# Encoder layer on eight cores: weights cast into the ring and paced by units at the start, and the mixer's input from a transposed copy from block 5 on

**Profiler page.** One profiled execution on the slowest core, in us unless ns is written; L12 is line 12 of the kernel. 1 busy time (PEld: TensorE's weight loads), 2 busy tenths in 40 slices (PEclk: granted clock), 3 DMA queues, 4 the chain that ended last, 5 costly groups with the idle time before them and its releaser, 6 DMA issues.

```text
span 4805.3 us, 74157 instructions; the slowest of 8 cores (4793.5 to 4805.3 us)
## 1 busy us (share of the span) xinstructions
PE 4638.0 (97%) x26296; PEld 2277.1 (47%) x26296; DVE 2267.9 (47%) x3613; ACT 1364.2 (28%) x2113; POOL 552.0 (11%) x904
## 2 busy tenths in 40 slices
PE   4788999999999999999999999999999999999998
PEld 2343445454444445454545454545444444445443
DVE  4343545454545444444545454545454544445443
ACT  2322323232232323223222232322223222222211
POOL 2001010101111010101010101010101101010200
PEclk8999999999999999999999999999999999999999
DMA  9969954545545454545454545454554545445543
GB/s 205 158 142 212 196 195 146 189 155 176 175 160 171 162 182 158 170 168 181 151 186 148 191 138 188 150 192 149 183 164 170 173 158 181 157 163 172 186 159 128
DMA packets 181668, 815.34 MB, mean 170 GB/s; under 512 B 16320, under 2 KB 63040, under 8 KB 117184
## 3 DMA queue, kind: packets, MB, share of 16 engines
q1 hardware_dynamic: 102528, 664.31, 41.0%
q0 software_dynamic: 78784, 146.29, 13.6%
HBM read 797.43 MB, written 76.02 MB: 182 GB/s over the span
## 4 chain that ended last, share of the span: by engine, by line
PE 92%; DMA 3%; issue 1%; DVE 1%; ACT 1%; SPq 1%; another core or an unknown queue 1%; POOL 0%; DVEq 0%; ACTq 0%; POOLq 0%
PE ps L888 69%; PE ps L986 15%; PE ps L1003 3%; PE ps L1018 2%; PE ps L921 2%; DMA sb_ring<-s_win 1%; DMA sb_xin<-x 1%; DMA sb_xw<-x 1%; SPq L800 0%; ACT sb_pexp L1106 0%; DVE sb_pT L1270 0%; DMA y<-sb_xw 0%; DMA s_x<-sb_xw 0%; DMA sb_ring<-s_wout 0%
## 5 line engine op out<-in xcount | busy, mean ns | idle before, releaser
L888 PE MATMUL ps<-sb_mx,sb_ring 128*128 128x512 bf16 x6688 | 1495.4, 379 | 0.3 <-DVE sb_hT L1246 0.3
L888 PE MATMUL ps<-sb_xnT,sb_ring 128*128 128x512 bf16 (+1 forms) x6112 | 1370.3, 379 | 27.7 <-ACT sb_tmp L1089 21.0
L888 PEld LDWEIGHTS ps<-sb_mx,sb_ring 128*128 128x128 bf16 x6688 | 651.4, 98 | 722.9 <-issue 1.1
L888 PEld LDWEIGHTS ps<-sb_xnT,sb_ring 128*128 128x128 bf16 x6112 | 592.3, 98 | 731.3 <-issue 56.5
L986 PE MATMUL ps<-sb_ring,sb_hT 128*128 128x512 bf16 x3520 | 787.9, 379 | 0.0
L1099 ACT ACTIVATE sb_tmp<-ps 128x512 f32<-128x512 f32 x440 | 262.6, 597 | 948.6 <-PE ps L888 948.3
L986 PEld LDWEIGHTS ps<-sb_ring,sb_hT 128*128 128x128 bf16 x3520 | 340.7, 98 | 381.6 <-issue 1.4
L1240 DVE SCALAR_TENSOR_TENSOR sb_tmp<-sb_tmp,ps 128x512 f32<-128x512 f32 x440 | 302.5, 688 | 458.9 <-ACT sb_tmp L1099 458.3
L1217 DVE SCALAR_TENSOR_TENSOR sb_tmp<-sb_tmp,ps 128x512 f32<-128x512 f32 x320 | 219.6, 687 | 585.0 <-PE ps L888 556.3
L850 POOL TENSOR_SCALAR sb_st<-sb_st 128x1 f32<-128x1 f32 x244 | 54.6, 224 | 3419.7 <-ACT sb_xntm L1052 2629.0
L1089 ACT ACTIVATE sb_tmp<-ps,sb_bg 128x512 f32<-128x512 f32 x320 | 219.5, 687 | 664.8 <-PE ps L888 601.5
(11 more groups left out here) (98 smaller groups left out, 3079.8 us busy)
## 6 DMA issues: line engine op xcount, KB each, us to landing
sb_ring<-s_wfi SPq DMA_DIRECT2D x220, 1024.0 KB, 5.7
sb_ring<-s_win SPq DMA_DIRECT2D x200, 1024.0 KB, 7.6
sb_ring<-s_wfd SPq DMA_DIRECT2D x80, 768.0 KB, 4.3
sb_ring<-s_wfd SPq DMA_DIRECT2D x80, 640.0 KB, 4.0
sb_ring<-s_wbr SPq DMA_DIRECT2D x40, 1024.0 KB, 5.4
sb_ring<-s_wout SPq DMA_DIRECT2D x40, 1024.0 KB, 11.0
y<-sb_xw POOLq DMA_DIRECT2D x76, 512.0 KB, 6.7
sb_xw<-x POOLq DMA_DIRECT2D x72, 512.0 KB, 8.8
```

What stands on the lines that cost most here:

```text
L888: ins = handle.matmul(out_ap, l, m, start=(start and k == 0), stop=(stop and k == n - 1), skip_group_check=not (start and stop))
```

**Old kernel.**

| | us |
|---|---|
| median of 3 runs | 5045.54 |
| lowest, highest | 4804.95, 5148.9 |
| the profiled execution | 4806.97 |
| its span (slowest core) | 4805.3 |
| span of the fastest core | 4793.5 |
| TensorE busy | 4638.0 (97%) |
| VectorE busy | 2267.9 (47%) |
| ScalarE busy | 1364.2 (28%) |
| GpSimd busy | 552.0 (11%) |
| DMA moved | 815.34 MB, mean 170 GB/s |

**Task.**

```python
def mixer(xn, w_in, b_gate, rpb, conv_w, w_attn_branch, w_conv_branch, w_out):
    proj = jnp.einsum('bld,de->ble', xn, w_in)
    ...
    q, k, v, u, bg, cg, gl = jnp.split(proj, splits, axis=-1)
    a = neighbourhood_attention(q, k, v, rpb)                           # (B, L, D_ATTN)
    c = bg * short_conv(cg * u, conv_w)                                 # (B, L, D_CONV)
    gates = jax.nn.sigmoid(gl + b_gate)                                 # (B, L, 2*D_MODEL)
    g_a, g_c = jnp.split(gates, 2, axis=-1)
    merged = g_a * jnp.einsum('ble,ed->bld', a, w_attn_branch) + g_c * jnp.einsum('ble,ed->bld', c, w_conv_branch)
    return jnp.einsum('bld,de->ble', merged, w_out)
...
def trunk(x, ...):
    for i in range(DEPTH):
        x = x + mixer(rms_norm(x, norm_mix_g[i]), ...)
        x = x + swiglu(rms_norm(x, norm_ffn_g[i]), w_ffn_in[i], w_ffn_down[i])
    return rms_norm(x, norm_final_g)
```

**Modification.** The host now lays out each weight group as 8 x 128 x 512 in one piece. The first five groups are cast straight into the five ring buffers, used from there, and stored to the scratch later (`wstore`); further casts are issued one per six units of TensorE, and each waits for a unit that has ended. All 14 early rows get buffers of their own and are loaded at once; the identity and the small tables go before most of them; ScalarE copies the transposes of the first ten. `weave` can keep two attention chunks in flight (`behind=2`) instead of one, used for blocks 1 and 2. From block 5 on, a second copy of x, channels by tokens, is loaded during the merge of the block two before, into the feed-forward's buffer and the row buffer; it is scaled by a gain per partition and by the reciprocal norms, which are written to DRAM and read back as one row for all partitions. The token rows are still loaded for the sums of squares; their scaling and TensorE's transposes fall away. The load of `xw` is issued 10 units after the store instead of 5.

```diff
...
     def cast_upto(self, n):
         while self.cast < min(n, len(self.first_use)):
-            self.put("cast", self.first_use[self.cast])
+            self.put("cast", self.first_use[self.cast], self.turns - 2 if self.turns > 1 else None)
             self.cast += 1

     def wnext(self, expect, keep=0):
-        early = (4, 5, 6, 8, 8, 11, 11, 12, 12, 13)
         u = self.use
-        self.cast_upto(early[u] if u < len(early) else 14 + (u - len(early)) * 3 // 4)
         assert self.wseq[u] == expect, (self.wseq[u], expect)
-        while self.loaded < min(u - keep + NSLOT, len(self.wseq), self.cap):
+        while self.loaded < min(u - keep + NSLOT, len(self.wseq)):
             li = self.loaded
+            if li == NSLOT:
+                for k in range(NSLOT):
+                    self.put("wstore", k, self.wseq[k])
             self.cast_upto(self.first_use.index(self.wseq[li]) + 1)
             self.put("wload", li, self.wseq[li])
             self.loaded += 1
...
         t = self.turn()
+        self.cast_upto(NSLOT + 1 + self.turns // 6)
         self.at[name] = t
...
     def pre_norm(self, b, i, lag=2):
-        self.norm_tile("m", b, i, lag)
+        if b < XT0:
+            self.norm_tile("m", b, i, lag)
+            return
+        self.square("m", b, i)
+        v = self.at["norm", "m", b, i]
+        self.xin_free = ("sumsq", v + 1)
+        self.norm_scaled[v] = ("xt", 8 * (b - XT0 + 1))
+        self.later(lag, lambda: self.put("rsave", b, i, v))
+
+    def xt_load(self, b):
+        self.put("xtload", b, self.xin_free)
+        self.xin_free = ("xt", 8 * (b - XT0 + 1))
+
+    def xt_extras(self, b):
+        return [(0.35, lambda: self.xt_load(b))] if XT0 <= b < self.NBT else []
+
+    def xt_scales(self, b):
+        return [((lambda c=c: self.put("xtscale", b, c)), None) for c in range(8)]


...
     def trs(self, b):
+        if XT0 <= b < self.NBT:
+            return self.xt_scales(b)
         return [((lambda i=i: self.pre_tr(b, i)), None) for i in self.pre_tiles(b)]


     def build(self):
         NB, NBT = self.NB, self.NBT
-        self.cast_upto(4)
+        self.cast_upto(NSLOT)
         self.put("memsets")
         self.put("eload", 0)
+        self.put("ident")
         self.put("gmix")
-        self.put("eload", 1)
-        self.put("ident")
-        for n in range(2, 5):
+        for n in range(1, len(EARLY)):
             self.put("eload", n)
+        self.put("consts", ("rbias", "bg16", "cw", "cm", "cvt", "gmt"))
         kv = self.kv_units((0, 1, 2))
         for n in range(len(EARLY) + 2):
             if n < len(EARLY):
                 self.square("e", *EARLY[n])
             if 1 <= n <= len(EARLY):
                 self.scale("e", *EARLY[n - 1])
-                if n - 1 + 5 < len(EARLY):
-                    self.put("eload", n - 1 + 5)
             if 2 <= n < NE + 2:
                 self.pre_tr(*EARLY[n - 2])
             if n >= 8:
                 kv.pop(0)[1]()
-        self.cap = len(self.wseq)
+        self.put("clearq")
         for h in range(NH):
             self.put("hload", h)
-        self.put("consts")
-        hx = [(0.05 + 0.1 * h, lambda h=h: self.put("head", h)) for h in range(NH)]
-        hx.append((0.85, lambda: self.put("constw")))
-        for i in range(4):
-            hx.append((0.9, lambda i=i: self.load_xw(1, i)))
+        self.put("consts", ("gffn", "gfin"))
+        hx = [(0.3 + 0.085 * h, lambda h=h: self.put("head", h)) for h in range(NH)]
+        hx.append((0.95, lambda: self.put("constw")))
         self.weave(kv + self.q_units(1), [], extras=hx)
-        self.weave(self.z_units((0, 1, 2)), self.attn_chunks(1), extras=self.conv_behind_z(1))
+        self.weave(self.z_units((0, 1, 2)), self.attn_chunks(1, behind=2), extras=self.conv_behind_z(1), behind=2)
         self.weave(self.q_units(2), self.trs(3))
-        self.weave(self.kv_units((3,)), self.attn_chunks(2, (0, 1)))
-        self.weave(self.z_units((3,)), self.attn_chunks(2, (2, 3)))
-        self.weave(self.bg_units(1) + self.merge_units(1), [], extras=self.pre_slow(4, 0))
+        self.weave(self.kv_units((3,)), self.attn_chunks(2, (0, 1), behind=2), behind=2)
+        self.weave(self.z_units((3,)), self.attn_chunks(2, (2, 3), behind=2), behind=2)
+        self.weave(self.bg_units(1) + self.merge_units(1), [],
+                   extras=self.slow_load(0.02, 4, 0) + self.slow_norm(0.5, 4, 0) + self.slow_load(0.72, 4, 1))
         self.put("move")
         self.guest = False
         self.weave(self.wout_units(1), [],
-                   extras=self.conv_extras(2) + [(0.3 + 0.23 * i, lambda i=i: self.put("spill", i)) for i in range(4)])
+                   extras=self.conv_extras(2) + self.slow_norm(0.3, 4, 1) + [(0.3 + 0.23 * i, lambda i=i: self.put("spill", i)) for i in range(4)])
         for i in range(4):
             self.load_xw(2, i)
         for b in range(2, NB + 1):
             nt = b + 2
             if b < NB:
-                self.weave(self.bg_units(b) + self.merge_units(b), [], extras=self.pre_slow(4, 2) if b == 2 else ())
-                self.weave(self.q_units(b + 1) + self.wout_units(b), self.trs(nt))
+                self.weave(self.bg_units(b) + self.merge_units(b), [], extras=self.xt_extras(b + 2) if b > 2 else (
+                    self.slow_load(0.02, 4, 2) + self.slow_norm(0.5, 4, 2) + self.slow_load(0.72, 4, 3)))
...
+
+        early_rows = [xin[:, :]] + [t.rearrange("p a b -> p (a b)").bitcast(F32) for t in (mx[:, 0:4, :],)] + [
+            xw[:, i, :] for i in range(4)] + [t.rearrange("p a b -> p (a b)").bitcast(F32) for t in (
+                mx[:, 4:8, :], aT[:, :, :], cT[:, :, :], zT[0][:, :, :], zT[1][:, :, :], zT[2][:, :, :],
+                qT[:, 0:2, :, :].rearrange("p a b c -> p a (b c)"), qT[:, 2:4, :, :].rearrange("p a b c -> p a (b c)"))]
+        stage_after = [None, 1, 6, 7, 8, 9, 10, 11]
+
+
+        xt_lo = hT[:, :, :].rearrange("p a b -> p (a b)").bitcast(F32).rearrange("p (c t) -> p c t", c=6)
+        xt_hi = xin[:, :].rearrange("p (c t) -> p c t", c=2)
+        r_all = gmix[:, 0:512]
...
+        def weight_in(g):
+            if g[0] == "wfd":
+                return w_fd_d[g[2]][KC0[g[1]][g[3]]:KC0[g[1]][g[3] + 1]].rearrange("k p w -> p k w")
+            return {"win": w_in_d, "wbr": w_br_d, "wout": w_out_d, "wfi": w_fi_d}[g[0]][g[1]].rearrange("k p w -> p k w")
...
                 if name == "wload":
                     li, g = a
                     src = weight_src(g)
-                    sp.wait_ge(cast_in[g], 16 * n_casts(g))
-                    if li >= NSLOT:
-                        how, n = order.group_done[li - NSLOT]
-                        if how == "half":
-                            sp.wait_ge(half_done, n)
-                        else:
-                            sp.wait_ge(*full(n))
+                    if g in first_groups:
+                        sp.wait_ge(stored[first_groups.index(g)], 16)
+                    else:
+                        sp.wait_ge(cast_in[g], 16)
+                    if li < 2 * NSLOT:
+                        sp.wait_ge(stored[li - NSLOT], 16)
+                    how, n = order.group_done[li - NSLOT]
+                    if how == "half":
+                        sp.wait_ge(half_done, n)
+                    else:
+                        sp.wait_ge(*full(n))
                     handle.dma_start(out=ring[li % NSLOT][:, 0:src.shape[1]], in_=src).then_inc(ring_in[li % NSLOT], 16)
+                elif name == "wstore":
+                    k, g = a
+                    sp.wait_ge(cast_in[g], 16)
+                    handle.dma_start(out=weight_src(g), in_=ring[k][:, :]).then_inc(stored[k], 16)
                 elif name == "eload":
                     n = a[0]
-                    if n >= 5:
-                        sp.wait_ge(scaled, at["scaled", "e", *EARLY[n - 5]])
-                    handle.dma_start(out=early_rows[n % 5], in_=x_d[tok(*EARLY[n]), :]).then_inc(
-                        xin_in if n % 5 == 0 else xw_in[n % 5 - 1], 16)
+                    handle.dma_start(out=early_rows[n], in_=x_d[tok(*EARLY[n]), :]).then_inc(early_in[n], 16)
...
+                elif name == "xtload":
+                    b, prev = a
+                    nt = xt_tokens(b)
+                    sp.wait_ge(*full(at["dn", b - 3, 1, 1, 3]))
+                    handle.dma_start(out=xt_lo[:, :, 0:nt], in_=xT_d[b][:, 0:6, 0:nt]).then_inc(xt_in, 16)
+                    sp.wait_ge(*early_of(prev))
+                    handle.dma_start(out=xt_hi[:, :, 0:nt], in_=xT_d[b][:, 6:8, 0:nt]).then_inc(xt_in, 16)
...
+                    g, unit = a
+                    if unit is not None:
+                        pool.wait_ge(*full(unit))
+                    dst = ring[first_groups.index(g)][:, :] if g in first_groups else weight_src(g)
+                    handle.dma_start(out=by_k(dst), in_=weight_in(g)).then_inc(cast_in[g], 16)
+                elif name == "clearq":
```

(105 more changed lines are left out.)

109 lines of the change are left out of this document (47 added, 62 removed).

**Estimate beforehand.** The prediction took TensorE to bound the kernel: 4805 us less 42 us of transposes and 75 us of idle time in the first 600 us gives 4688 us, range 4645 to 4745 us.

**After the run.** The edit hardly moved the run time (+0.4%).

| | before | after |
|---|---|---|
| median, all runs (13 and 13) | 4806.84 us | 4840.95 us |
| lowest | 4803.09 us | 4818.4 us |
| ratio, with its 95% interval | | 1.004 [1.0023, 1.0057] |
| span of the slowest core (profiled execution) | 4805.3 us | 4829.3 us |
| TensorE busy, x instructions | 4638.0 us, 26296 | 4640.6 us, 25768 |

528 matmuls fewer took no less busy time. In some executions the cores of one die run at a lower granted clock and the kernel takes up to 18% longer; the medians above include these, while the ratio and all that follows leave them out.

What follows compares the result with a forecast made beforehand.

Steps and rivals of the forecast that it cites:

- the front: First 600 us of the kernel, where TensorE is idle for 145 us; 75 us were to go, leaving 70 us.
- the one on DMA: Settled blocks: the copy's 34 MB beside 815 MB, at a DMA share of 0.50, is free if loads land in time.
- the case for "slower": Needs the late copy to hold up TensorE in each of 17 blocks, over 7 us each; chance 0.04.
- the first term: Mixer input from block 5 on: 528 TensorE transposes at 80 ns each fall away, saving 42 us.
- the second term: Idle time of TensorE in the first 600 us: 35 us saved before 100 us, 25 until 300, 15 after; 75 in sum.
- the forecast's own bound: Start of the kernel: 2 MB for each of five groups plus 7 MB of rows need about 80 us; some 40 us idle stay.

Runs made afterwards that it cites:

- the front alone: Changed kernel with the transposed copy of x switched off for every block; 4760.9 and 4764.6 us, ratio 0.988 to the kernel before.

**Why the prediction was wrong.**

The forecast was 4688 us, faster by over 2%: 4805 us, less 42 us for transposes on TensorE, less 75 us of idle time in the front. The change made the kernel 0.4% slower (ratio 1.004, interval 1.0023 to 1.0057; 4818 to 4841 us, against 4803 us before at best). On core 7, the slowest, the forecast was missed by 145 us, and three terms make up 144 of them: 90 us for small writes that the sum left out, together with the copy of x, 43 us in the front (75 forecast, 32 won by the first store of y), and 11 us in the price of the transposes.

**The main cause: 128 four-byte writes per tile and a 2 MB load meet at each block's end.** The reciprocal norms go to DRAM from 128 partitions, one write of 4 bytes each. Behind such a write of 512 bytes in all, packets of other transfers stood open for up to 14 us, and the DMA engines moved 16 GB/s for 12 us. Weight loads issued in those 12 us were held back to the next ones, where the stores of y and the new copy of x also stood; a store took 12.5 us to land instead of 6.7, once 19.3 us. GpSimd, waiting for it in program order, made an addition late, ScalarE kept a PSUM bank for it, and TensorE stood idle for 3.3 us and lost clock (25 matmuls in a slice of 10 us at a granted clock of 0.83, 48 in an ordinary one). One block took 232.5 us on the slowest core.

With all but one of a tile's 128 writes left out and the copy whole and in its place, a block took 226.9 us, TensorE was idle for 0.01 us in 3600 us, and the kernel took 4722 to 4747 us. With the writes kept and a quarter of the copy, a block took 226.9 to 228.3 us and the kernel 4756 to 4771 us; with the copy's load moved later, 227.7 to 228.3 us. So (232.53 - 226.93) x 16 = 90 us is the price of the two together on that core. The copy without the writes costs nothing; the writes cost between nothing and 21 us in 16 blocks beside a quarter of the copy. How much they cost with no copy at all was not measured. Even without them the kernel stayed 34 to 59 us above the forecast, by the other two terms.

**The step that failed** is the one on DMA: it counts only the copy's 34 MB as added work and puts it at nothing, "free if loads land in time", since the DMA share was 0.50. The copy's bytes were free, as the run without the writes shows. The sum has no term for the reciprocal norms, whose 66 writes took about 12 us of the 16 engines each. Nor did it ask what the mean share of 0.50 hides: at a block's end the share was 1.03 before the change too (10 us from 2220 us on, core 4, at 318 GB/s), and what the writes hold back is added there. The copy's place in the order, 0.35 of the merge, is 18 us after the feed-forward's end by matmuls, but SyncE runs ahead of TensorE, and a block's copy was issued at 2219.3 us, one microsecond before the last store of y. That the copy would be issued some 30 us ahead of use came true and was beside the point: that copy's first use came at 2266.2 us, and no wait of VectorE for it shows; the stores beside it were late. And the case for "slower", that no wait between 600 and 4200 us hints at it, took TensorE's idle time of before, 0.2 us, for a sign of slack on the DMA side, which it isn't.

The trace agrees with the Trainium skill, "DMA: Bandwidth & Descriptors", section "Issuing engines are not separate DMA queues": DMAs from different issuing engines end on the same 16 DMA engines and interleave there. Here writes issued by GpSimd held up weight loads issued by SyncE. The same page of the Trainium skill, section "Latency and other measured facts" puts a round trip to HBM at no less than about 800 ns, however small the transfer; as an estimate, 8 writes one after another on each of 16 engines would be 6.4 us. The measured 12 us is about twice that, and decides. Why the engines stand still so long stays open.

**The transposes, the first term, were right in kind and too large.** 42 us came from TensorE's busy time in their rows, 94.87 us for 1180, 80 ns each. These rows hold two kinds, the transposes of normalised rows, of which the change takes a part, at 76 ns, and those of attention at 96 ns (kernel before, core 4, 1230 to 4600 us):

```profile
L921 PE MATMUL ps<-sb_ident,sb_xntm 128*128 128x128 bf16 x944 | 72.1, 219 | 0.0
L921 PE MATMUL ps<-sb_ident,sb_atm 128*128 128x128 bf16 x236 | 22.7, 219 | 0.0
```

In the run without the four-byte writes, where TensorE was idle for 0.01 us in 3600, a block was 228.78 - 226.93 = 1.85 us shorter for 32 transposes, 58 ns each: 31 us for all 528. The chain of waits before had said so: 8 transposes took 0.45 us there.

```profile
2037.50 0.45 PE ps L921 x8
2037.95 5.18 PE ps L888 x24
```

So busy time overstated this small group by a third. That it counts the overlap with the neighbouring matmuls as its own is the likely reason, not shown.

**The front, the second term, was about half as large as forecast.** 75 us were expected; with the front alone the kernel took 4761 to 4765 us, about 42 us less than before. Casting the first weights straight into the ring and the longer lookahead did part of what was said. In the first 200 us on core 7 the wait for the first weights fell from 44.5 to 19.1 us, that for the identity (13.4 us) went, and that for exponentials fell from 18.4 to 8.5 us, but that for scaled rows, which was to go as well, rose from 12.4 to 24.5 us. Idle time fell by 25 us before 100 us, where 35 us were forecast although the forecast's own bound left some 40 of 68 us there (45 were left), and by 16 us from there to 300 us (from 45 to 29), where 25 us were. But after 300 us, where 15 us were to be saved, only 2 us were (32 to 30): from 300 to 400 us it rose from 21 to 30 us, all in waits for weights, and after that it fell from 12 us to nothing. The waits of that stretch, core 7 after:

```profile
PE ps L962 <- DMA sb_ring<-s_win: 22.8, 3, 15.1
PE ps L962 <- DMA sb_ring<-s_wout: 7.9, 1, 7.9
```

The prediction bounded DMA for five groups and the rows only, 17 MB. All casts and loads of the front have to pass: before, the share was about 1 in 500 of the first 600 us, with a gap of 0.55 from 200 to 300 us. The change filled the gap, and with the front alone the share fell to 0.54 to 0.64 after 500 us. So the casts ended about 100 us earlier, yet TensorE still waited for weights in the middle. That the casts' bytes are the bound of this stretch is read from the shares and wasn't tried by a run of its own.

The clock took its part as well. On the slowest cores TensorE ran from 300 to 500 us at a granted clock of 0.75 and 0.83, that is, partly at 1.2 instead of 2.4 GHz, after standing idle for 30% of a stretch; so 44 us less idle in 600 us brought the first store 32 us earlier on core 7 of the changed kernel. With the front alone, two cores at 0.76 and 0.84 took 39 us less than before, and six cores at 0.83 to 0.87 and 0.97 to 1.00 took 52 to 65 us less, with like idle time. The prediction counted idle time only. Why the clock fell lower on two cores of eight is open.

Some 6 to 10 us of the gain of the front alone came after block 18: the distance between the first stores of y of the last two blocks fell from 302 to 306 us to 296 to 298 us. The later issue of the rows, which is in both kernels, is the likely reason; it wasn't tried apart.

**What to carry to other kernels.**

Price a transfer by the pieces it falls into as well as by its bytes: 128 writes of 4 bytes, one from each partition, cost all 16 DMA engines about 12 us, time for some 4 MB at the 343 GB/s that follow, and they held up the loads of another queue. The profile's totals don't tell: with and without these writes it counts 174704 packets, and 852.15 or 852.12 MB. Before adding a load to a stage with a low mean share, look at that share in pieces of some 10 us around the time when the load will really be issued, and ask which in-order engine waits for another transfer there. When idle time goes, look at the clock as well. And take the price of small matmuls from the chain or from a block's length, not from their busy time.

**What the runs showed of the hardware.**

- A DMA of 128 four-byte elements, one from each partition to DRAM, took about 12 us of all 16 DMA engines (793 us for 66 of them, other packets' waiting included). Its own packets are 16 of 32 bytes and 15 ns; the packets behind them, of either queue, stood open for up to 14.1 us, 1910 of them for over 3 us on core 7, and none did so there without the writes (longest 2.9 us). Weight loads issued in that time hardly moved (16 GB/s, against 185 GB/s in the same phase without the writes).
- A 128x128 transpose between matmuls of 512 columns cost TensorE 58 ns, where its own mean duration in the trace is 219 ns and its share of busy time 76 ns.
- An idle spell of 3.3 us of TensorE in a settled block came with a granted clock of 0.83 in that slice of 10 us, and 16 matmuls behind it took 5.3 us instead of 3.6 us. In 3600 us TensorE was idle for 62 us on core 7, and the blocks' loss over the same length was 5.60 us in each of 232.53, 87 us; the other 25 us passed while it was busy, at a mean granted clock of 0.99 instead of 1.00.
- In the front, two cores with 101 and 102 us of idle time in 600 us and a granted clock of 0.76 and 0.84 from 300 to 500 us reached the first store of y at 575 and 577 us; a core with 106 us of idle time and 0.85 and 1.00 reached it at 561 us.
